# Late value products of a two-layer hybrid decoder: all five tiles ahead of linear attention's first channel tile

## The edit

Late value tiles 3 (the sample tokens) and 4 (the last prompt tile) move from the second channel tile to the place ahead of the first one, behind tile 2, on TensorE and on ScalarE. TensorE's first channel tile waits for all late copies before its off-diagonal products, since these reuse banks 6 and 7. In the second channel tile `idle_products` stands where the late tiles were: 20 in place of tile 3, three after each within-block product and six after the state update in place of tile 4.

```diff
--- before.py
+++ after.py
@@ -1122,10 +1122,10 @@
                 copy_kdt(0)
                 exps(0, REST[:SOON])
                 late_values(2)
+                late_values(3)
+                late_values(4)
                 for ct in range(CT):
                     exps(ct, REST[SOON:])
-                    if ct == 1:
-                        late_values(3)
 
                     if ct + 1 < CT:
                         exps(ct + 1, FIRST[:EARLY])
@@ -1133,8 +1133,6 @@
                     nc.scalar.activation(E_rows, ps[:, 0:2, :].rearrange("p a t -> p (a t)")[:, 0:T], ACT.Copy).then_inc(e_ready, 1)
                     if ct + 1 < CT:
                         exps(ct + 1, FIRST[EARLY:])
-                    if ct == 1:
-                        late_values(4)
                     m0, np2 = (0, 2, 3)[ct], CT_HEADS[ct] // 2
                     for k in range(np2):
                         osq, _, osq_s = norm_at[ct][k]
@@ -1532,6 +1530,8 @@
                 turn_kd(0)
                 pe.wait_ge(v_ready, N_VAL * L + TT + 1 + 1)
                 late_values(2, range(KC))
+                late_values(3, range(KC))
+                late_values(4, range(KC))
                 for ct in range(CT):
                     nh = CT_HEADS[ct]
                     it0 = L * CT * NI + ct * NI
@@ -1551,6 +1551,7 @@
 
                     n_off = TT * (NBLK - 1)
                     if ct == 0:
+                        pe.wait_ge(v_ready, N_VAL * (L + 1))
                         for n in range(n_off):
                             op = off_blocks(n)
                             if n == n_off - 1:
@@ -1568,10 +1569,7 @@
                     if ct:
                         idle_products(4, 1, NS)
                         pe.wait_ge(orinv_ready, 4 * L + (2, 3)[ct - 1])
-                        if ct == 1:
-                            late_values(3, range(KC))
-                        else:
-                            idle_products(10, 1, NS)
+                        idle_products(20 if ct == 1 else 10, 1, NS)
                         pe.wait_ge(mixl_ready, 4 * L + (2, 3)[ct - 1])
                         for n in range(n_off):
                             op = off_blocks(n)
@@ -1588,10 +1586,7 @@
                                                   const["to_row"][:, BLK - 1 - row:BLK - 1 - row + P], pj[:, :, q, :],
                                                   start=row == 0, stop=j == SUB - 1, skip_group_check=True)
                         op.then_inc(prod_used, 1)
-                        if ct == 1:
-                            late_values(4, (j,))
-                        else:
-                            idle_products(3, 3)
+                        idle_products(3, 3)
 
                     pe.wait_ge(e_ready, CT * L + ct + 1)
                     if ct:
@@ -1628,8 +1623,6 @@
 
                     if nh == 4:
                         pe.wait_ge(a_ready, n_a + 2)
-                    elif ct == 1:
-                        late_values(4, range(SUB, KC))
                     else:
                         pe.wait_ge(as_ready, CT * L + ct + 1)
                         idle_products(6, 2)
```

## What the kernel has to compute

```python
def gated_linear_chunked(q, k, v, log_a, s0, chunk):
    # S_t = diag(a_t) S_{t-1} + k_t v_t^T,  o_t = S_t^T q_t, chunk by chunk
    def step(S, inp):
        qc, kc, vc, gc = inp
        b = jnp.cumsum(gc, axis=1)
        decay = jnp.exp(jnp.where(causal, b[:, :, None] - b[:, None, :], -jnp.inf))
        A = jnp.einsum('btshk,bshk->btsh', decay * qc[:, :, None], kc)
        o = (jnp.einsum('btsh,bshv->bthv', A, vc)
             + jnp.einsum('bthk,bhkv->bthv', qc * jnp.exp(b), S))
        b_last = b[:, -1]
        S = (jnp.exp(b_last)[..., None] * S
             + jnp.einsum('bshk,bshv->bhkv', kc * jnp.exp(b_last[:, None] - b), vc))
        return S, o

def token_mixers(h, ...):
    proj = h @ w_in
    (a_q, a_k, a_v, a_lr, a_g, b_q, b_f, b_i, b_g, c_q, c_k, c_v) = jnp.split(proj, offsets, axis=-1)
    o_a, s_gla = gated_linear_chunked(..., heads(a_v, GLA_HEADS), ...)
    o_b, s_hgrn = gated_linear_chunked(..., heads(b_i, HGRN_HEADS), ...)
    v = heads(c_v, ATT_HEADS)      # the values of the softmax attention
    o_c = dilated_attention(q, k, v)
```

## Baseline

| | |
|---|---|
| time, median of 3 runs | 1962.94 us (1960.54 to 1963.03) |
| profiled execution | 1960.67 us, span 1959.0 us |
| mean granted TensorE clock of the profiled execution | 0.976 |
| busy: TensorE matmul / VectorE / ScalarE / GpSimd | 1859.5 / 1025.7 / 836.3 / 296.7 us (95% / 52% / 43% / 15%) |
| chain that ended last, by engine | PE 83%, DVE 6%, DMA 6%, ACT 2%, POOL 1% |
| the late products' line in that chain (PE ps L1513) | 3% of the span |

### Profiler output for the unedited kernel

How to read it: one execution, slowest core, us unless ns; L and a number is a source line. 1 busy time by engine, 2 the same in 40 slices (tenths; PEclk the granted TensorE clock), 3 DMA queues, 4 the chain that set the end, 5 groups by cost and what they waited for, 6 DMA issues and landing times.

```text
span 1959.0 us, 36982 instructions
## 1 busy us (share of the span) xinstructions
PE 1859.5 (95%) x15324; PEld 1611.0 (82%) x15324; DVE 1025.7 (52%) x1462; ACT 836.3 (43%) x1226; POOL 296.7 (15%) x352
## 2 busy tenths in 40 slices
PE   6999898999999999999999898999899999999996
PEld 5999677679999999999999677679777777777775
DVE  6344764444444234434344754444566667666764
ACT  5343341553222122223444331553556656656664
POOL 3001643020000000001100643020511011001100
PEclk9999898999999999999999898999899999999998
DMA  7441023954763356533542012963858777777773
GB/s 272 165 168 66 17 92 127 414 238 150 250 241 127 111 202 248 192 101 121 181 184 84 36 73 109 415 263 114 255 211 281 271 264 281 274 281 280 257 288 109
DMA packets 81341, 382.55 MB, mean 195 GB/s; under 512 B 10304, under 2 KB 10720, under 8 KB 73632
## 3 DMA queue, kind: packets, MB, share of 16 engines
q1 hardware_dynamic: 73456, 359.80, 50.1%
q0 software_dynamic: 7760, 20.93, 3.6%
HBM read 361.88 MB, written 86.73 MB: 229 GB/s over the span
## 4 chain that ended last, share of the span: by engine, by line
PE 83%; DVE 6%; DMA 6%; ACT 2%; POOL 1%; issue 1%; SPq 0%; POOLq 0%; ACTq 0%; DVEq 0%
PE ps L1407 39%; PE ps L1946 17%; PE ps L1953 6%; DMA scratch<-vcache 3%; PE ps L1513 3%; PE ps L1456 2%; DMA weight_ring<-vcache 2%; PE ps L1401 2%; PE ps L1423 2%; DVE expert_weights_lo L2065 2%; PE ps L1549 1%; ACT expert_weights_hi L940 1%; PE ps L1587 1%; POOL scratch L779 1%; DVE residual L2129 1%
## 5 line engine op out<-in xcount | busy, mean ns | idle before, releaser
L2065 DVE TENSOR_TENSOR expert_weights_lo<-weight_ring,expert_weights_hi 128x1408 fp32r<-128x1408 f32 (+1 forms) x144 | 210.2, 1492 | 93.3 <-ACT expert_weights_hi L940 90.7
L940 ACT ACTIVATE expert_weights_hi<-weight_ring 128x1408 fp32r<-128x1408 f32 (+1 forms) x144 | 178.3, 1262 | 88.2 <-PE ps L1946 88.2
L1407 PE MATMUL ps<-ffn_in_hi,weights_hi 128*128 128x288 f32 x704 | 208.8, 297 | 4.4 <-issue 2.3
L1407 PE MATMUL ps<-ffn_in_lo,weights_hi 128*128 128x288 f32 x704 | 207.7, 295 | 0.0
L1407 PE MATMUL ps<-ffn_in_hi,weights_lo 128*128 128x288 f32 x704 | 207.0, 294 | 0.0
L1407 PE MATMUL ps<-proj_in_hi,proj_weights_hi 128*128 128x288 f32 x608 | 184.9, 304 | 5.8 <-DVE proj_weights_lo L2082 5.6
L1946 PE MATMUL ps<-expert_weights_hi,item_in_hi 128*128 128x352 f32 x512 | 171.9, 336 | 9.6 <-DVE expert_weights_lo L2065 5.7
L1407 PE MATMUL ps<-proj_in_lo,proj_weights_hi 128*128 128x288 f32 x608 | 180.0, 296 | 0.0
L1407 PE MATMUL ps<-proj_in_hi,proj_weights_lo 128*128 128x288 f32 x608 | 179.5, 295 | 0.0
L1946 PE MATMUL ps<-expert_weights_hi,item_in_lo 128*128 128x352 f32 x512 | 166.0, 324 | 0.0
L1946 PE MATMUL ps<-expert_weights_lo,item_in_hi 128*128 128x352 f32 x512 | 165.6, 323 | 0.0
(11 more groups left out here) (387 smaller groups left out, 4296.7 us busy)
## 6 DMA issues: line engine op xcount, KB each, us to landing
weight_ring<-w_gu_moe SPq DMA_DIRECT2D x89, 704.0 KB, 6.8
ok_s<-kcache SPq DMA_DIRECT2D x16, 2032.0 KB, 10.3
ov_s<-vcache SPq DMA_DIRECT2D x16, 2032.0 KB, 10.1
weight_ring<-w_dn_moe SPq DMA_DIRECT2D x55, 512.0 KB, 6.4
residual<-w_gu_moe SPq DMA_DIRECT2D x39, 704.0 KB, 7.6
weight_ring<-w_gu SPq DMA_DIRECT2D x44, 512.0 KB, 3.8
weight_ring<-w_feat SPq DMA_DIRECT2D x38, 512.0 KB, 3.6
residual<-w_dn_moe SPq DMA_DIRECT2D x33, 512.0 KB, 4.3
```

The source lines that it names most:

```text
L940: nc.scalar.activation(EWh[:, j % NW, 0:w], slot[:, 0:w], ACT.Copy).then_inc(ew_hi, 1)
L1407: op = nc.tensor.matmul(out, x, y, start=k == 0 and n == 0, stop=k == kn - 1 and n == 2)
L2065: v.tensor_tensor(EWl[:, j % NW, 0:w], slots[q][:, 0:w], EWh[:, j % NW, 0:w], ALU.subtract).then_inc(ew_split, 1)
```

## Forecast, written ahead of the run

TensorE was taken to set the pace where the change acts. Per layer +11.2 us added and -1.5 us taken away gave net +9.7 us, about +19 us over two layers: 1982 us predicted, range 1973 to 1989.

## Measured

Change in run time: +1.5%.

| | before | after |
|---|---|---|
| time, median (range) of 4 runs | 1961.74 us (1957.60 to 1963.03) | 1989.53 us (1987.69 to 1991.38) |
| ratio, 95% interval | 1 | 1.0146 (1.0134 to 1.0157) |
| profiled execution, span | 1959.0 us | 1987.4 us |
| mean granted TensorE clock of the profiled execution | 0.976 | 0.970 |

The account below looks back on a forecast made before the run.

Parts of the forecast that it names:

- the first channel tile has no slack: First channel tile, layer 0: TensorE sets the pace, VectorE idles 2.60 us for it; work put ahead delays everything behind.
- 11.2 us per layer: Ahead of the first channel tile: sample tile 3.60 us, fourth prompt tile 6.87, copy wait 0.58, two hand-overs about 0.7.
- the second tile was to become 1.5 us shorter: Second channel tile, per layer: 1.3 us from replacing the sample tile, some 0.2 us from thinner fillers between block products.
- 20 constant products took 2.29 us: Second channel tile: price basis for the 20 fillers replacing the sample tile, put at about 2.3 us.
- a gain of 1.3 us: Second channel tile: the sample tile's 3.60 us become about 2.3 us of constant products.
- The normalised outputs that they were to bridge: Second channel tile: finished at 258.36 us, 1.9 us after the sample products began, so 20 constant products suffice.
- a lower clock as a risk: Second channel tile: being thinner, it could lower the granted clock there and add some microseconds.
- The 1.5 us of slack: Second channel tile: output products waited 1.52 us for VectorE anyway, so the remaining 3.70 us of late products lie in slack.
- the second layer repeats the first: Layer 1's linear attention: same code, so net +9.7 us per layer becomes about +19 us.
- the cache loads behind linear attention kept the delay: Behind linear attention: cache loads wait for its end, so the delay was expected to reach the kernel's end.

## Review

### Why the prediction was right in direction and too small in size

**Main cause: the moved work was put where TensorE sets the pace.** The prediction said that the first channel tile has no slack, and charged 11.2 us per layer for two late tiles and the wait for their copies. Measured were 11.4 us in either layer, 22.8 us in the two layers, of 27.8 us in all. Before, the late products (16 records, 6.87 us) ran without a gap into the off-diagonal products, and VectorE already stood idle 2.60 us for TensorE in that tile; a row of another engine waiting for this one is what shows the lack of slack. With seven eighths of the two moved tiles left out (18.3 us in both layers), the late part shrank by 9.0 us per layer and the ratio fell from 1.0146 to 1.0061, or by 16.7 us: nearly all of it was on the path.

**Failed step: the second tile was to become 1.5 us shorter; it became 1.9 us longer in each layer.** That is 6.8 of the 8.8 us by which the forecast was short. Two parts of it can be told apart.

- *The price of the filler.* The prediction read "20 constant products took 2.29 us" from a row with x20. In fp32 every product leaves two records in the trace (a late tile of 8 products shows as x16), so x20 are ten products. The 20 products that replaced the sample tile took about 4.5 us (an estimate: 40 of the 48 records that last 5.41 us), 0.9 us more than the 3.60 us of real work that they replaced, where the prediction had put a gain of 1.3 us. The normalised outputs that they were to bridge were ready at 272.11 us, the next products began at 274.69 us. With ten instead of twenty the off-diagonal products came 2.2 us sooner and the ratio was 1.0122 instead of 1.0146, some 4.7 us, though the intervals overlap. Of the 2.2 us, 0.7 to 1.1 were left at the end of the second tile; the rest of the gain in time arose in the third tile, 1.6 us per layer at a shorter fall of the clock. So the 4.7 us are only in part the filler's own.
- *The granted clock.* The prediction named a lower clock as a risk of "some microseconds" and put nothing for it into the sum. Before the change layer 0 ran from 244 to 300 us at 1.00 (2.4 GHz), the whole second tile. After it, the second tile's mean was 0.87 in both layers: in layer 0 the clock fell to 0.50 (1.2 GHz) from about 288 to 298 us, and 48 records of short products took 5.18 us instead of 2.76. The 1.5 us of slack that VectorE had left there was used up, and about 1 us stayed as delay (the 1.9 us less the 0.9 us of the filler). The reason that the prediction gave for such a fall, a thinner tile, was not borne out: with constant products of the old shapes in it the tile still lost its clock (0.57 over 276 to 284 us).

**Also outside the sum:** the clock in the other tiles. In the first tile of layer 0 it fell in both kernels while TensorE waited 5.22 us for VectorE, but after the change it came back later (257 us against 242 us, 33.0 us against 30.3 us behind the tile's start), in the middle of the output products; that tile became 1.2 us longer, and layer 1's 0.9 us. In the third tile it cost 1.6 us more in layer 0 and nothing more in layer 1. About 2 us came back in the rest of the program, 1.6 us of it in the first expert's gather, where 20 records took 3.57 us instead of 5.16: there the lower clock had struck the kernel before. In sum: 2 x 11.4 for the added work, 2 x 1.9 for the second tile, 2.1 for the first and 1.6 for the third are 30.3 us. The spans differ by 28.4 us, and the 2 us are what is left between the two, a balance of 1.1 and 1.5 us lost and 4.7 us gained; so the sum closes by construction and is no proof of its parts.

**Right:** the second layer repeats the first, and the cache loads behind linear attention kept the delay. **What stays open:** why the clock falls in the second tile after the change. It fell there with the tile thin or filled to its old length, with 10 or 20 fillers, and with constants or data as operands; filling the tile gave a ratio of 1.0163 and did not help, feeding the fillers with data 1.0140 and 1.0127, neither clear of the interval of the same kernel with constants; the trace of the filled one with data is that of its slowest execution. It fell there too with seven eighths of the two tiles left out ahead of the first tile: 0.66 over 275 to 285 us and 0.50 over 285 to 295 us, and the second tile took 43.1 and 41.5 us. So the fall does not need the full length of the added work ahead. In the changed kernel the fall began some 0.6 us behind a wait of TensorE of 1.52 us; before the change waits of 0.89 and 1.52 us in that tile passed without one. What all these kernels share is that the second tile has no real late product in it; three late tiles ahead with stand-ins in the second tile, which would tell this from the move, was not run. Each kernel also has one trace only, and the place of a fall is not set by the instructions alone: in layer 0's first tile, the same in the changed kernel and in the one with the filled second tile, the clock fell at about 243.6 us in one and 238.7 us in the other, while the tile's first products stood 1.0 us apart.

### What to carry to other kernels

Before work is moved, ask for both places which engine waits for which: work on TensorE can hide where TensorE's rows have idle time ahead of them, and costs its full length where other engines' rows wait for TensorE, as the moved tiles did here. A filler is priced by its instructions, not by its records, and it should end when the result that it bridges is ready. Where an engine's granted clock changes within a run, a sum of durations at the full clock is a lower bound for a stage that is changed, even one that ran at the full clock before: the second tile's mean went from 1.00 to 0.87 here.

### What the runs showed of the hardware that was not expected

- The granted clock fell within stretches in which TensorE's records leave no gap. With the second tile filled with products of the moved tiles' shapes, fed with keys and queries, it was 1.00 over 258 to 276 us, with 18.00 of 18.00 us busy, and 0.50 over 278 to 284 us, with 6.00 of 6.00 us busy. What ran across the fall were the off-diagonal products, 16 records of 32 columns with a weight load each, and then the block products. The Trainium skill ("TensorE: Matmul & The Clock Gate", Part 1) describes the lower clock as the default that activity lifts and idle time brings back. The first tile of layer 0 agrees in the changed kernel: there the clock fell to 0.50 within the 5.22 us for which TensorE waited. The fall in the filled second tile is not behind idle time that the records show.
- A real stretch and a filled one of the same shapes did not run alike: the second tile took 38.1 us before, 42.7 us with constant products of those shapes and 42.4 and 43.1 us with data, in each case at the same place in the program but behind five late tiles instead of three. That the five tiles make the difference is not shown: with seven eighths of the last two left out the second tile, thinly filled, took 43.1 and 41.5 us.
